# Unused products of TensorE among the q/k norms' spreads and behind the routing's token counts

## What was changed

`idle_products` can now write other columns and read other constants. Two unused products of 264 columns stand ahead of the second group of spreads; one of 128 columns stands before each of the eight spreads of the second and third groups; two of 264 columns stand between the token counts and the first gather. All of them multiply by `ones` (128 x 128).

```diff
-            def idle_products(b, n):
+            def idle_products(b, n, columns=slice(0, T), at=0):
 
                 for i in range(n):
-                    pe_mm(bank[b][:, 0:T], lhsT=ones, rhs=con[:, 0:T], start=True, stop=True)
+                    pe_mm(bank[b][:, columns], lhsT=ones, rhs=con[:, at:at + columns.stop - columns.start], start=True, stop=True)
...
-            def spreads(first):
+            def spreads(first, idle=False):
 
                 for i in range(first, first + 4):
+                    if idle:
+                        idle_products(3, 1, slice(P, 2 * P))
                     spread(i)
...
             turn_mod(4, 2)
-            spreads(4)
+            idle_products(3, 2, slice(P, P + T))
+            spreads(4, True)
             pe.wait_ge(mod_row, 5)
             modulate(6, 0)
             turn_mod(5, 3)
-            spreads(8)
+            spreads(8, True)
             pe.wait_ge(mod_row, 6)
             modulate(7, 1)
...
             pe_mm(bank[7][0:NE, 0:1], lhsT=last, rhs=ones[0:NSA, 0:1], start=False, stop=True).then_inc(stage("route"), 1)
+            idle_products(0, 2, at=C_LEV + P)
```

## The program it belongs to

```python
def l2norm(x):
    xf = x.astype(jnp.float32)
    return xf * lax.rsqrt(jnp.sum(xf * xf, axis=-1, keepdims=True) + NORM_EPS)
...
    q = l2norm(q.reshape(Bn, T, GDN_HEADS, GDN_DK)) * GDN_DK ** -0.5
    k = l2norm(k.reshape(Bn, T, GDN_HEADS, GDN_DK))
...
    logits = h.astype(jnp.float32) @ lw['w_router'].astype(jnp.float32) + lw['b_router'].astype(jnp.float32)
    top_v, top_e = lax.top_k(logits, TOP_K)              # 4 of 32 experts
    gate = jax.nn.softmax(top_v, axis=-1).astype(h.dtype)
...
        gu = xb @ lw['w_gu'][e] + lw['b_gu'][e]          # (1024 x 2048 weights of expert e)
        gt = jnp.minimum(gu[:, :D_EXPERT], SWIGLU_LIMIT)
        up = jnp.clip(gu[:, D_EXPERT:], -SWIGLU_LIMIT, SWIGLU_LIMIT)
        act = (up + 1.0) * gt * jax.nn.sigmoid(SWIGLU_ALPHA * gt)
        return act @ lw['w_dn'][e] + lw['b_dn'][e]       # (1024 x 1024)
```

## The kernel as it stood

| | us |
|---|---|
| median of 3 runs | 1571.49 (1571.43 to 1575.75) |
| span of the profiled execution | 1568.2 |
| TensorE busy | 1501.6 (96%) |
| VectorE, ScalarE busy | 486.5, 332.1 |
| DMA | 541.39 MB, mean 345 GB/s |

### One profiled run, no edit

How to read it: one execution, slowest core, us unless ns; L and a number is a source line. 1 busy time by engine, 2 the same in 40 slices (tenths; PEclk the granted TensorE clock), 3 DMA queues, 4 the chain that set the end, 5 groups by cost and what they waited for, 6 DMA issues and landing times.

```text
span 1568.2 us, 24420 instructions
## 1 busy us (share of the span) xinstructions
PE 1501.6 (96%) x9769; PEld 786.0 (50%) x9769; DVE 486.5 (31%) x1134; ACT 332.1 (21%) x791; POOL 6.8 (0%) x13
## 2 busy tenths in 40 slices
PE   6999899999999999999999999999999999999996
PEld 5788885776577686433333333333333333333333
DVE  2666566323301024323222232132212321321324
ACT  2333551223312102111112111111111111111113
POOL 0000000000000000000000000000000000000000
PEclk9999999999999999999999999999999999999999
DMA  9848443534499975799999999999999999999994
GB/s 393 346 159 351 199 164 121 224 125 150 140 326 367 345 298 216 284 425 427 428 428 428 428 429 428 428 429 428 429 429 428 428 428 429 428 429 428 428 428 180
DMA packets 60167, 541.39 MB, mean 345 GB/s; under 512 B 7202, under 2 KB 11810, under 8 KB 29506
## 3 DMA queue, kind: packets, MB, share of 16 engines
q1 hardware_dynamic: 59378, 534.65, 82.8%
q0 software_dynamic: 720, 5.76, 0.9%
HBM read 533.54 MB, written 6.84 MB: 345 GB/s over the span
## 4 chain that ended last, share of the span: by engine, by line
PE 75%; DMA 15%; DVE 7%; issue 2%; ACT 1%; SPq 0%; ACTq 0%; DVEq 0%
PE banks L572 22%; DMA ring<-w_gu 13%; PE banks L618 12%; PE banks L1378 9%; PE banks L921 5%; PE banks L552 4%; PE banks L1203 2%; DMA ring<-wpre 2%; DVE regA L728 2%; PE banks L1135 2%; PE banks L589 2%; PE banks L1019 2%; PE banks L840 1%; PE banks L1228 1%; DVE regA L726 1%
## 5 line engine op out<-in xcount | busy, mean ns | idle before, releaser
L572 PE MATMUL banks<-ring,regA 128*64 128x512 f32 x1536 | 342.4, 594 | 6.6 <-DMA ring<-w_gu 6.6
L572 PEld LDWEIGHTS banks<-ring,regA 128*64 128x64 f32 x1536 | 107.7, 137 | 221.4 <-issue 205.3
L701 DVE TENSOR_TENSOR regB<-regB,banks 128x528 f32<-128x528 f32 x128 | 81.5, 699 | 327.6 <-PE banks L552 327.6
L618 PE MATMUL banks<-ring,regC 128*64 128x512 f32 x768 | 170.1, 595 | 1.2
L667 ACT ACTIVATE regA<-regA 128x512 f32<-128x512 f32 x32 | 20.2, 630 | 524.3 <-DVE regA L723 524.3
L723 DVE TENSOR_SCALAR regA<-banks 128x512 f32<-128x512 f32 x32 | 22.1, 692 | 342.0 <-PE banks L589 342.0
L618 PEld LDWEIGHTS banks<-ring,regC 128*64 128x64 f32 x768 | 54.3, 137 | 101.5 <-issue 95.7
L527 PE MATMUL banks<-regC,regA 128*64 128x512 f32 (+1 forms) x396 | 99.2, 619 | 1.0 <-DVE regA L693 1.0
L921 PE MATMUL banks<-low,ring 128*128 128x264 f32 x320 | 72.2, 387 | 0.9 <-ACT regC L1620 0.9
L552 PE MATMUL banks<-regA,regC 64*128 64x264 f32 x512 | 71.6, 409 | 0.0
L921 PEld LDWEIGHTS banks<-low,ring 128*128 128x128 f32 x320 | 60.5, 190 | 12.1 <-issue 1.8
(11 more groups left out here) (519 smaller groups left out, 1757.3 us busy)
## 6 DMA issues: line engine op xcount, KB each, us to landing
ring<-w_gu SPq DMA_DIRECT2D x96, 2048.0 KB, 25.6
ring<-w_dn SPq DMA_DIRECT2D x48, 2048.0 KB, 27.6
ring<-wpre SPq DMA_DIRECT2D x41, 2048.0 KB, 13.4
regC<-w_gu SPq DMA_DIRECT2D x16, 2048.0 KB, 25.3
low<-w_gu SPq DMA_DIRECT2D x16, 2048.0 KB, 25.6
ring<-kvT SPq DMA_DIRECT2D x64, 256.0 KB, 4.7
ring<-kv SPq DMA_DIRECT2D x64, 256.0 KB, 6.2
regC<-w_dn SPq DMA_DIRECT2D x8, 2048.0 KB, 29.0
```

Of the source, the lines that this page charges most:

```text
L572: mm = pe_mm(bank[x // 2][SLOT * (x % 2):SLOT * (x % 2 + 1), :], lhsT=hg[:, k % 4, SLOT * (k // 4):SLOT * (k // 4 + 1)], rhs=weights_k[:, ...
L618: mm = pe_mm(bank[5][SLOT * y:SLOT * (y + 1), :], lhsT=actT[:, m % 4, SLOT * (m // 4):SLOT * (m // 4 + 1)], rhs=slots[s][:, D * (m % 4) + ...
L701: V.tensor_tensor(pair, pair, banks[:, b:b + 2, 0:T], ALU.add).then_inc(acc_added, 1)
```

## A guess before measuring

TensorE's own work at the half clock was taken to bound both places. Expert 0 starting 4.7 us earlier and 0.2 us among the norms gave 4.9 us at most; 4.6 us less was expected: 1566.9 us, range 1565.3 to 1571.8.

## Measured

New time over old: 1.0045, so close to no change.

The changed kernel is slower: 1579.62 us median of 18 runs (1572.03 to 1584.17) against 1571.72 us (1568.95 to 1575.75, 18 runs), ratio 1.0045 with a 95% interval of 1.0032 to 1.0057, or 5 to 9 us.

What follows compares the result with a forecast made beforehand.

Steps and rivals of the forecast that it cites:

- both places: The norms' spreads and modulates, and the routing's gather to expert 0: bound by TensorE's work, at 1.2 GHz after a short wait.
- The cost of the order: Among the norms, full-height products end the spreads' overlap: third group about 2.6 us, second 0.5 us more; place 0.2 us gained.
- 3.0 us won from the clock less 1.9 and 0.5: Norms: half clock costs 1.6 us in one modulate, about 0.9 before, 0.5 in spreads; lost overlap counts against it.
- That filling the wait brings the full clock, among the norms: Norms: unused products bring the full clock, where the half clock costs 1.6, about 0.9 and 0.5 us.
- The routing: Token counts to expert 0: products fill the 0.95 us wait; gather and following stretch each shrink 2.4 us, expert 0 4.7 earlier.
- The way to a slower kernel: Both places: clock falls nevertheless, products around filled waits being small; serialised spreads add about 1.5 us: 1573.0 us, no own chance.

## Review

### Why the prediction was wrong

Forecast were 1566.9 us (1565.3 to 1571.8), a gain of 4.6 us; measured were 1579.62 us and a loss of 0.45%, which had been given a chance of 0.04. The main cause: eight unused products of all 128 rows stand between spreads that read 4 rows each, in one of four strips of 32. Side by side, four such spreads overlap and take 0.7 us; each pair of product and spread takes 1.06 us, so a group takes 4.2 us, and in the changed kernel TensorE is what bounds this stretch. With the same ten products in the same stretch, but each group's four ahead of its spreads, the kernel took 0.9987 times the time before; with them between the spreads, 1.0036 times. The order costs in two ways, by the lost overlap and by a lower granted clock.

- **That TensorE's own work bounds both places.** This holds for the changed kernel: TensorE had no wait among the norms, and of the 6.8 us lost there 6.0 were left at 242 us into the span. In the kernel before it does not hold for the second group of spreads: there the loads waited for VectorE (0.17 us before three of the four), and four spreads took 2.02 us at the full clock.
- **The cost of the order.** The prediction saw that a full-height product ends the spreads' overlap, and gave the third group 2.6 us and the second 0.5 us more; the place was counted as 0.2 us gained. (Its own terms, 3.0 us won from the clock less 1.9 and 0.5, give 0.6.) This is the step that failed, by size: 2.6 us for four is 0.65 us a pair, about what the two products take in streams of their own kind (0.22 and 0.45 us), and the pair takes 1.06 us. Four pairs at the full clock took 4.2 us, for the forecast 2.6 in the third group, and in place of the 2.0 us of the four spreads in the second. From the `turn_mod` ahead of the spreads to the next modulate, the second group took 5.55 us in place of 3.29, the third 5.40 in place of 1.60 (partly at the half clock in both kernels): 6.1 of the 6.8 us lost. By length times clock, the estimate at an equal clock is 5.3 us for the whole stretch.
- **What the pair pays for.** At each change from spread to product the weight loads stood still for 0.35 us; eight loads of such products behind each other ran without that idle time, and a load of 0.19 us started every 0.11 us, while the product before was running. The Trainium skill ("TensorE: Matmul & The Clock Gate", Part 3, Packing small matmuls) says that a weight load overlaps running matmuls only where their row groups differ. The traces agree in part: the pair waits, and with products of 4 rows of the spread's own strip between them a group took 0.90 us; but the stream of full-height products overlapped its loads on the same rows, and here the measurement decides. So what was paid, eight times over, is most likely the change of height; it is not shown alone, as the products of 4 rows also wrote another bank.
- **That filling the wait brings the full clock, among the norms.** This failed too. TensorE had no wait at all from 118 us on, and the clock fell to 0.50 for about 3.4 us from 131.3 us and for 6.8 us from 138.2 us, 10.2 us together where it had been 6.8. Removing a wait was not enough.
- **The routing.** Forecast was that two products in the 0.95 us wait ahead of the gather bring expert 0 forward by 4.7 us, if the clock then stays up. Where it stayed up, the mechanism and the size were right: 4.4 us less from gather to expert 0 (6.4 for 10.8 us), in both profiles of the whole change. But in the profile of a kernel with these two products alone the clock was at 0.50 there in spite of them and the stretch took 10.85 us, and that kernel's time was 0.9993 (0.9975 to 1.0011) of the time before. That the clock stays up was taken as given and is a chance. The wait left as it was is not always as dear either: in three profiles of kernels without these products the stretch took 9.5 us.
- **The way to a slower kernel** that the prediction named, 1573.0 us, held both of what happened, the clock falling nevertheless and the spreads no longer overlapping, but put the spreads at 1.5 us in all. That the clock falls because the products are small was not shown.

The lost overlap does not explain the median alone. Every run gives its time and its mean granted clock. Taking twice (1 less the clock) times the span as the time at 1.2 GHz, a straight line through the launches gives, at 25 us of it, 1571.4 us for the kernel before (31 launches) and 1575.6 us for the changed one (18 launches): 4.2 us at an equal clock. The median launch of the changed kernel has a clock of 0.989 and of the one before 0.992; that is some 9 us more at 1.2 GHz, and at the 0.42 us each of the changed kernel's line about 4 us. The two make the 8 us of the medians. The same lines for the kernels with the norms' ten products alone give 1574.7 us with the products between the spreads and 1573.0 us with them ahead (10 launches each): 1.7 us of the 7.5 us between their medians (one traced stretch of each gives about 3); the rest is the clock, 0.990 against 0.995. So the order moved the clock too, and by these lines that was the larger part of its effect. It also means that the products ahead are not free: 1.6 us over the kernel before at an equal clock, which their higher clock made up for. These splits are worked out from clocks given to three digits, so they are rough. Why the order moves the clock stays open, and so does in which stretches the launches of the changed kernel over 1578 us spend their additional half clock, since both its profiles are of launches below that.

### What to carry to other kernels

Small matmuls on separate row strips are cheap only next to each other: before anything is put between them, read what the pair costs from start to start, not from the rates of the two in a stream. Filler work, if it has to be there, costs less ahead of such a group, or on the strip of its own neighbour; neither of the two showed a gain here (0.9987, 0.9972 to 1.0001; and 1.0016, 1.0003 to 1.0029). And a filled wait is not yet a kept clock: look at the granted clock in several launches before the gain is put into a sum, and compare launches at an equal clock before a difference in time is put down to the work alone.

### What the runs showed of the hardware

- The granted clock fell while TensorE was busy without a gap: among the norms of the changed kernel, at 131.3 us and at 138.2 us, both in stretches of spreads on 4 rows alternating with full-height products. In the launch in which the group's products stood ahead, it stayed at 1.00 from 122 to 140 us.
- The places change from launch to launch. Two waits of 0.72 and 0.65 us near 540 us passed at 1.00 in the profile before and were followed by 0.60 from 548 to 552 us in the one after. The Trainium skill ("TensorE: Matmul & The Clock Gate", Part 1, The HAM clock gate) says that the gate's counting runs freely and does not start with the kernel, so that one kernel measures differently from run to run. The 18 launches of the changed kernel, with mean clocks from 0.986 to 0.995, differ in that way; what made them differ no run here shows.
- Weight loads of full-height products of 128 columns, 0.19 us each, started every 0.11 us in a stream; between a spread on 4 rows and such a product the loads stood still for 0.35 us.
- Four products of 128 columns and four of 264, all on 4 rows and alternating between four strips, took 0.90 us; four of 264 columns alone took 0.66 us.
